# x read by channels, with 1/rms spread by products with ones, and x's squares in one go at the start

### What is the reference?

```python
def hybrid_layer(x, ...):
    mod = silu(c) @ w_ada + b_ada
    shift, scale, gate = split(mod, 3)
    h = rmsnorm(x, g_norm) * (1.0 + scale) + shift        # x: 4096 tokens x 1024 channels per core
    z = h @ w_in                                          # pv pg q k v gg a_low mg_pool mg_gla
    log_a = log_sigmoid(a_low @ w_alpha_up + b_alpha) / 16
    ...                                                   # causal pooling, chunked gated linear attention
    merged = sigmoid(mg_pool) * (y_pool @ w_pool_out) + sigmoid(mg_gla) * (y_gla @ w_gla_out)
    return x + gate * (merged @ w_out)                    # then a last rmsnorm
```

### Which lines change?

From the second pair on, x is read a second time from a copy in which channels come first (x_t, laid out on the host). The transposes and the scaled copy of x are gone there. In their place VectorE puts 1/rms on the diagonal of two 128x128 bfloat16 matrices, high part and rest ("xd"), TensorE multiplies them by ones, which leaves 1/rms of every token on all partitions ("rb"), ScalarE copies it out, and VectorE multiplies each block of 128 channels by it and applies the modulation ("xc"). The next pair's first products wait for all eight blocks. In the first pair the squares of tiles 4 and 5 come ahead of the first transposes' evictions, which VectorE now does, and the loads of wal and w_up are issued after the second and third weight block and no longer first.

```diff
+            at.setdefault(56 + 5 * s, []).append(("xd", p + 1, s))
+        for a in range(2):
+            at.setdefault(73 + 20 * a, []).append(("rb", p + 1, a))
...
+        if p + 1 < NP and j in (1, 4, 7):
+            out.append(("xc", p + 1, j // 3))
...
+        if p + 1 < NP and i in (0, 2, 3, 5, 6):
+            out.append(("xc", p + 1, 3 + (0, 2, 3, 5, 6).index(i)))
...
 def all_stages():
     out = []
-    for a in range(2):
-        for s in range(4):
-            out += [("xs", 0, 4 * a + s), ("xm", 0, 4 * a + s)]
-        out += [("xb", 0, 4 * a + i) for i in range(4)]
+    for s in range(8):
+        out += [("xs", 0, s), ("xm", 0, s)]
+        if s == 5:
+            out += [("xb", 0, i) for i in range(4)]
+    out += [("xb", 0, 4 + i) for i in range(4)]
...
+        xrb = [view(r_w, 8192 + 2048 * a, (T,), F32) for a in range(2)]
+        dhi = view(r_w, 12288, (4, 128), BF16)
+        dlo = view(r_w, 13312, (4, 128), BF16)
+        xch = [view(r_w, 14336 + 4096 * i, (2 * T,), F32) for i in range(2)]
+        xjunk = view(r_w, 22528, (D,), BF16)
...
+                elif st == "rb":
+                    pe.wait_ge(S["x_lo"], 8 * (p - 1) + 4 * i + 4)
+                    pe.matmul(bk(key), lhsT=ones[:, :], rhs=dhi.rearrange("p a b -> p (a b)"), start=True, stop=False)
+                    pe.matmul(bk(key), lhsT=ones[:, :], rhs=dlo.rearrange("p a b -> p (a b)"), start=False, stop=True).then_inc(S["rb_ps"], 1)
...
-                        pe.wait_ge(S["xb_sb"], 8 * p + 4 * i + 4)
+                        pe.wait_ge(S["xb_sb"], 8 * p + 8)
...
-                    act.activation(out=xn[i], in_=xt[i % 2] if p else x0[i], func=AF.Square, accum_out=xss[:, i:i + 1]).then_inc(S["x_sq"], 1)
-                elif st == "xb" and p == 0:
-                    a, kp = divmod(i, 4)
-                    act.wait_ge(S["xb_ps"], n)
-                    act.copy(out=hT[a][:, 2 * kp:2 * kp + 2, :], in_=bk(key).bitcast(BF16).rearrange("p (k t) -> p k t", k=2)).then_inc(S["xb_sb"], 1)
+                    if p and i:
+                        act.wait_ge(S["x_sq"], n - 1)
+                    act.activation(out=xjunk if p else xn[i], in_=xt[i % 2] if p else x0[i], func=AF.Square, accum_out=xss[:, i:i + 1]).then_inc(S["x_sq"], 1)
+                elif st == "rb":
+                    act.wait_ge(S["rb_ps"], n - 2)
+                    act.copy(out=xrb[i], in_=bk(key)).then_inc(S["rb_sb"], 1)
...
-                    dve.tensor_scalar(out=xn[i], in0=xt[i % 2] if p else x0[i], scalar1=xrs[:, i:i + 1], scalar2=None, op0=ALU.mult).then_inc(S["x_xn"], 1)
-                elif st == "xb" and p:
+                    dve.tensor_scalar(out=xn[i], in0=x0[i], scalar1=xrs[:, i:i + 1], scalar2=None, op0=ALU.mult).then_inc(S["x_xn"], 1)
+                elif st == "xb" and p == 0:
                     a, kp = divmod(i, 4)
                     dve.wait_ge(S["xb_ps"], n)
+                    dve.tensor_copy(out=hT[a][:, 2 * kp:2 * kp + 2, :], in_=bk(key).bitcast(BF16).rearrange("p (k t) -> p k t", k=2)).then_inc(S["xb_sb"], 1)
+                elif st == "xd":
+                    dve.wait_ge(S["x_rs"], n)
+                    if i == 4 or (i == 0 and p > 1):
+                        dve.wait_ge(S["rb_ps"], 2 * (p - 1) + i // 4)
+                    dve.tensor_scalar(out=dhi[:, i % 4, :], in0=ident[:, :], scalar1=xrs[:, i:i + 1], scalar2=None, op0=ALU.mult).then_inc(S["x_hi"], 1)
+                    dve.wait_ge(S["x_hi"], n - 8)
+                    dve.scalar_tensor_tensor(out=dlo[:, i % 4, :], in0=ident[:, :], scalar=xrs[:, i:i + 1], in1=dhi[:, i % 4, :], op0=ALU.mult, op1=ALU.subtract).then_inc(S["x_lo"], 1)
+                elif st == "xc":
+                    dve.wait_ge(xc_in[i % 2], 16 * (4 * (p - 1) + i // 2 + 1))
+                    dve.wait_ge(S["rb_sb"], 2 * p)
                     dve.wait_ge(S["mgg_ps"], 16 * p)
-                    pT = bk(key).bitcast(BF16).rearrange("p (k t) -> p k t", k=2)
-                    for kk in range(2):
-                        k = 2 * kp + kk
-                        m = dve.tensor_scalar(out=hT[a][:, k, :], in0=pT[:, kk, :], scalar1=g1c[:, k:k + 1], scalar2=shc[:, k:k + 1], op0=ALU.mult, op1=ALU.add)
+                    for a in range(2):
+                        m = dve.tensor_tensor(out=hT[a][:, i, :], in0=xch[i % 2][:, a * T:(a + 1) * T], in1=xrb[a], op=ALU.mult)
+                    m.then_inc(S["x_raw"], 1)
+                    dve.wait_ge(S["x_raw"], n - 8)
+                    for a in range(2):
+                        m = dve.tensor_scalar(out=hT[a][:, i, :], in0=hT[a][:, i, :], scalar1=g1c[:, i:i + 1], scalar2=shc[:, i:i + 1], op0=ALU.mult, op1=ALU.add)
                     m.then_inc(S["xb_sb"], 1)
...
-            pool.wait_ge(S["dve_zero"], 2)
-            pool.dma_start(out=wal[:, :, 0:16], in_=wal_d).then_inc(S["wal_in"], 16)
-            for g in range(4):
-                pool.dma_start(out=w_up[32 * g:32 * g + 16, :], in_=wup_d).then_inc(S["wup_in"], 16)
...
                         issue_head(2)
+                        if i == 3:
+                            pool.wait_ge(S["dve_zero"], 2)
+                            pool.dma_start(out=wal[:, :, 0:16], in_=wal_d).then_inc(S["wal_in"], 16)
+                            for g in range(4):
+                                pool.dma_start(out=w_up[32 * g:32 * g + 16, :], in_=wup_d).then_inc(S["wup_in"], 16)
...
+            def load_channels(p, k):
+                sp.dma_start(out=xch[k % 2], in_=xt_d[p, k]).then_inc(xc_in[k % 2], 16)
...
+                    load_channels(p + 1, 0)
+                    load_channels(p + 1, 1)
...
+                elif st == "xd" and i + 2 < 8:
+                    sp.wait_ge(S["x_sq"], n)
                     load_x(p, i + 2)
+                elif st == "xc" and i + 2 < 8:
+                    sp.wait_ge(S["x_raw"], n - 8)
+                    load_channels(p, i + 2)
...
+        m["x_t"] = f(m["x"].reshape(NP, 2 * T, 8, 128).transpose(0, 2, 3, 1))
```

More of the change, by code:

```diff
@@ L27 @@
 COPIES = ("pv0", "pv1", "wo0", "wo1")
-PER = dict(xb=8, al=2, up=8, v=16, q=8, k=8, gg=16, pv=16, pg=16, mgp=16, wpo=16, mgg=16, wgo=16, wo=16,
+PER = dict(xb=8, rb=2, al=2, up=8, v=16, q=8, k=8, gg=16, pv=16, pg=16, mgp=16, wpo=16, mgg=16, wgo=16, wo=16,
            kt=8, sc=8, ot=8, o=8, d=8, fold=16, ga=2, ada=8)
@@ L95, in middle @@
             at.setdefault(54 + 5 * s, []).append(("xs", p + 1, s))
-            at.setdefault(56 + 5 * s, []).append(("xm", p + 1, s))
+            at.setdefault(56 + 5 * s, []).append(("xd", p + 1, s))
+        for a in range(2):
+            at.setdefault(73 + 20 * a, []).append(("rb", p + 1, a))
     out = []
@@ L109, in back @@
             out.append(("wog", 0, 8 + j))
-        if p + 1 < NP and j % 2:
-            out.append(("xb", p + 1, j // 2))
+        if p + 1 < NP and j in (1, 4, 7):
+            out.append(("xc", p + 1, j // 3))
     first = [g for s in range(4) for g in rows_out(p, s)]
@@ L114, in back @@
         out += [("wgo", p, 8 + i)] + first[i]
-        if p + 1 < NP and i % 2:
-            out.append(("xb", p + 1, 4 + i // 2))
+        if p + 1 < NP and i in (0, 2, 3, 5, 6):
+            out.append(("xc", p + 1, 3 + (0, 2, 3, 5, 6).index(i)))
     return out
@@ L180, in build_nc @@
     x_d = din("x", [NTOK, D])
+    xt_d = din("x_t", [NP, 8, 128, 2 * T])
     cols_d = din("cols", [128, 36])
@@ L236, in build_nc @@
         ident = sb("ident", [128, 128], BF16)
+        ones = sb("ones", [128, 128], BF16)
         trimask = sb("trimask", [128, 128], BF16)
@@ L303, in build_nc @@
         names = ["cols_in", "bc_in", "wal_in", "wup_in", "wg_in", "pool_set", "dve_set", "dve_zero", "sc", "scb", "colsum",
-                 "x_sq", "x_var", "x_rs", "x_xn", "adac", "mod", "ln", "scan", "dec", "edge",
+                 "x_sq", "x_var", "x_rs", "x_xn", "x_hi", "x_lo", "x_raw", "adac", "mod", "ln", "scan", "dec", "edge",
                  "h_in", "h_out", "l_out", "wsum", "fix", "psw", "pl", "yp", "v_act", "g_up", "s_bf", "sq", "var", "rs", "on",
@@ L318, in build_nc @@
         x_in = [es.enter_context(nc.semaphore(f"x_in{j}")) for j in range(8)]
+        xc_in = [es.enter_context(nc.semaphore(f"xc_in{j}")) for j in range(2)]
         r_in = [es.enter_context(nc.semaphore(f"r_in{j}")) for j in range(NYO + 5)]
@@ L348, in taken @@
                     eng.wait_ge(S["g_up"], n_of(old))
+                elif old[0] == "rb":
+                    eng.wait_ge(S["rb_sb"], n_of(old) - 2)
                 elif old[0] != "v":
@@ L421, in _ @@
                     if p:
-                        pe.wait_ge(S["xb_sb"], 8 * p + 4 * (s // 4) + 4)
+                        pe.wait_ge(S["xb_sb"], 8 * p + 8)
                     for k in range(8):
@@ L520, in _ @@
                     if p:
-                        act.wait_ge(S["xb_ps"], 8 * p + 8)
+                        act.wait_ge(S["xb_sb"], 8 * p + 8)
                     act.copy(out=alT[i], in_=bk(key)).then_inc(S["al_sb"], 1)
@@ L794, in _ @@
```

(11 more changed lines are left out.)

### What did one profiled run look like?

How to read it: one execution, slowest core, us unless ns; L and a number is a source line. 1 busy time by engine, 2 the same in 40 slices (tenths; PEclk the granted TensorE clock), 3 DMA queues, 4 the chain that set the end, 5 groups by cost and what they waited for, 6 DMA issues and landing times.

```text
span 1269.1 us, 22089 instructions; the slowest of 8 cores (1266.0 to 1269.1 us)
## 1 busy us (share of the span) xinstructions
PE 1223.7 (96%) x6576; PEld 599.2 (47%) x6576; DVE 607.8 (48%) x992; ACT 500.4 (39%) x1062; POOL 353.9 (28%) x534
## 2 busy tenths in 40 slices
PE   1899999999999999999999999999999999999997
PEld 1445554454444455454444454545444445555443
DVE  3453565446573146362565226544357324635135
ACT  4162445342154445534035344544215444542402
POOL 6000344214420045221431015421342004521043
PEclk9999999999999999999999999999999999999999
DMA  9996822796379314752178633454237931383103
GB/s 207 169 169 108 185 36 67 152 197 147 78 189 219 84 34 68 147 136 84 34 174 178 179 67 67 76 142 117 67 72 188 217 73 34 68 183 67 67 1 133
DMA packets 29504, 148.47 MB, mean 117 GB/s; under 512 B 4368, under 2 KB 4560, under 8 KB 18384
## 3 DMA queue, kind: packets, MB, share of 16 engines
q0 software_dynamic: 12544, 78.22, 37.3%
q1 hardware_dynamic: 16848, 68.84, 16.1%
HBM read 204.29 MB, written 20.97 MB: 177 GB/s over the span
## 4 chain that ended last, share of the span: by engine, by line
PE 91%; DMA 4%; DVE 1%; POOL 1%; issue 1%; ACT 0%; POOLq 0%; DVEq 0%; ACTq 0%; SPq 0%
PE ps L368 66%; PE ps L465 9%; PE ps L424 8%; DMA yp<-w_ada 3%; PE ps L500 1%; PE ps L487 1%; PE ps L488 1%; PE ps L494 1%; DMA rw<-x 1%; PE ps L393 1%; POOL t L874 1%; PE ps L442 1%; PE ps L417 1%; PE ps L477 1%; PE ps L471 1%
## 5 line engine op out<-in xcount | busy, mean ns | idle before, releaser
L368 PE MATMUL ps<-hT,slot 128*128 128x512 bf16 x2944 | 652.7, 379 | 1.1 <-ACT t L586 0.9
L368 PEld LDWEIGHTS ps<-hT,slot 128*128 128x128 bf16 x2944 | 285.5, 98 | 329.1 <-issue 2.4
L797 POOL DMA_DIRECT2D slot<-w_blocks x70 | 43.1, 616 | 403.8 <-PE ps L368 285.7
L465 PE MATMUL ps<-slot,t 128*128 128x512 bf16 x512 | 119.8, 379 | 3.3 <-POOL t L874 3.3
L368 PE MATMUL ps<-sgg,slot 128*128 128x512 bf16 x512 | 117.7, 379 | 0.0
L368 PE MATMUL ps<-yp,slot 128*128 128x512 bf16 x512 | 113.9, 379 | 0.0
L424 PE MATMUL ps<-slot,hT 128*128 128x512 bf16 x456 | 104.9, 379 | 0.0
L874 POOL TENSOR_TENSOR t<-t,tmp 128x512 bf16<-128x512 bf16 x64 | 76.4, 1195 | 100.7 <-DVE tmp L773 100.7
L617 ACT ACTIVATE junkf<-yo 128x1024 bf16<-128x1024 f32 x27 | 28.4, 1052 | 141.4 <-DVE yo L785 141.4
L685 DVE TENSOR_TENSOR rqk<-ps,rw 128x512 bf16<-128x512 f32 x64 | 44.2, 691 | 82.8 <-PE ps L368 57.7
L752 DVE SCALAR_TENSOR_TENSOR G_f<-G_f,decay,ps 128x256 f32<-128x256 f32 x128 | 53.0, 477 | 61.3 <-PE ps L494 61.2
(11 more groups left out here) (123 smaller groups left out, 1321.7 us busy)
## 6 DMA issues: line engine op xcount, KB each, us to landing
slot<-w_blocks POOLq DMA_DIRECT2D x70, 1024.0 KB, 11.7
rw<-x SPq DMA_DIRECT2D x29, 512.0 KB, 7.9
yo<-x SPq DMA_DIRECT2D x27, 512.0 KB, 6.9
y<-yo SPq DMA_DIRECT2D x27, 512.0 KB, 5.6
slot<-wscr SPq DMA_DIRECT2D x12, 1024.0 KB, 5.2
y<-rw SPq DMA_DIRECT2D x5, 512.0 KB, 2.7
rv<-x SPq DMA_DIRECT2D x4, 512.0 KB, 7.9
rqk<-x SPq DMA_DIRECT2D x4, 512.0 KB, 12.7
```

The costliest lines, as they stand in the source:

```text
L368: m = pe.matmul(bk(key), lhsT=slot[:, k, j * 128:(j + 1) * 128], rhs=rhs3[:, k, :], start=(k == 0), stop=(k == 7))
L465: m = pe.matmul(bk(key), lhsT=t1[s // 4][:, k, (s % 4) * 128:(s % 4 + 1) * 128], rhs=sl[:, k, :], start=(k == 0), stop=(k == 7))
L797: pool.dma_start(out=slots[num[(p, b)] % NSLOT][:, :, :].rearrange("p k n -> p (k n)"), in_=wb_d[WROW[b]]).then_inc(slot_in["cast", num[(p ...
```

### How long did it take before?

| | before |
|---|---|
| median of three runs | 1271.28 us (1271.06 to 1271.84) |
| the profiled execution, its span | 1270.67 us, 1269.1 us on the slowest core |
| PE (TensorE) busy | 1223.7 us, 96% |
| DVE (VectorE) busy | 607.8 us, 48% |
| ACT (ScalarE) busy | 500.4 us, 39% |
| POOL (GpSimd) busy | 353.9 us, 28% |
| chain that ended last | PE 91%, DMA 4%, of it w_ada 3% |
| longest waits of PE | 28.2 us in 2 times for VectorE's scaled x, L649 |

### What was predicted before the run?

TensorE was taken to bound the kernel away from the start, transfers the start; 1271.3 us less 8 saved in the pairs plus 14 lost at the start gave 1277 us, range 1264 to 1284.

### Did it help?

Change in run time: +2.0%.

The changed kernel takes 1297.8 us (1296.86 to 1299.41) against 1271.56 us before: ratio 1.0205, 95% interval 1.0191 to 1.0219, 26 us slower. Runs in which the cores of one die show a lower granted clock are left out, and where that was so of the second die in every run, the slowest of the first four cores is compared.

What follows compares the result with a forecast made beforehand.

Steps and rivals of the forecast that it cites:

- the start: Before the first low-rank product: w_ada shares the engines with x, so that product comes about 14 us late.
- the step on the pairs: Pairs two to four: transposes removed, two pairs of 512-column products added per pair, VectorE's blocks fit; net 8 us saved.
- x was less late than forecast: At the start: seven x tiles and the first weight block put the last x tile near 44 us, not 20.
- the last transposes: At the start: they were to begin near 48 us instead of 31.8.
- the way from there to the low-rank product: From the last transposes' start to the low-rank product: 25.4 us before, said to shrink by little.
- wal, which landed at 68 us as forecast: At the start: wal, behind two weight blocks, was to land near 68 us, just before the low-rank product.
- how large a turn is: Transfers at the start: the two queues were said to alternate packet by packet, read from g_final's 35.6 us beside weight blocks.
- The removed transposes: Pairs two to four: 24 groups at 0.45 us save 10.8 us, added products cost 2.7 us; net 8 us saved.
- a channel block of 2.2 us: VectorE in the pairs: about 2.2 us per channel block, an estimate, said to fit between its evictions.

### Why was the prediction wrong?

The forecast was slower, 1277 us, made of 14 us lost at the start and 8 us saved in the pairs. The kernel took 1297.8 us. The direction was right, the start was right in its mechanism and nearly in its size, and the step on the pairs failed: 16 us were lost there. The low-rank product below is TensorE's product of hT with wal; the first one ends the start. The kernels with one edit are compared by the slowest of the first four cores, which took 1268.8 us before and 1293 to 1295 us changed.

- **The start: about 14 us were forecast, 10.9 were measured at the first low-rank product (68.2 against 57.2 us) and 12.6 at the second.** The mechanism was that w_ada, no longer behind wal's small packets, shares the engines with x. It held: four x tiles that took 12.7 us to land (the median of four) took 26.4, and the last was squared at 38.4 us. With only the loads of wal and w_up moved, the kernel before went from 1268.8 to 1279.4 us; with only these put back in front, the changed kernel fell to 1285.6 us, its last x tile there at 20.3 us. The sizes within it were off, and two errors partly cancelled. x was less late than forecast (44 us), so the last transposes came 9.8 us late and not 16. But the way from there to the low-rank product did not shrink by 2 us; it grew by 1.1, because wal, which landed at 68 us as forecast, now came last: TensorE waited 3.6 us for it on the slowest core, and 9.6 us on one core of a second profile. The traces show that the two queues share the engines, not how large a turn is; the Trainium skill, DMA: Bandwidth & Descriptors, section Queues, rings and completion order, states that each engine takes turns between the queues it has work for, a packet at a time.
- **The removed transposes: 8 us net were forecast, and they exist.** One group displaced 0.45 us of the product stream. With 1/rms read from PSUM, a core took 1208.4 us from the first low-rank product to the end against 1211.8 before, although it waited 3.5 us more for the adds and 1.7 us for the last block.
- **The step that failed: that a channel block of 2.2 us fits between VectorE's evictions.** This is the main cause of the missed size. Undisturbed, a block took 2.0 us (1.28 and 0.74), so the estimate of its work was good; beside GpSimd's adds it took 3.0 us, against 0.99 us for the eviction it replaces. Even the short block did not quite fit: before, TensorE waited 3.3 us in all for the adds, and with blocks of 2.0 us 6.8 us. All evictions go through VectorE in order, so in the changed kernel the adds came late: TensorE waited 13.7 us for them instead of 3.3, and 5.5 us for the last block. The forecast had no term for what comes behind a wait either: on the slowest core every wait of 2.9 us or more was followed by slow products (eight took 3.57 us instead of 1.89 at a granted clock of 0.50), about 9 us in all. Low-rank product to end: 1227.8 us instead of the 1204 that the forecast implied. Without the multiplication, and with every transfer kept, the time was 1276.4 us instead of 1293 to 1295.
- **What made the block so long:** two multiplications with both inputs in SBUF took 1.28 us when GpSimd was idle and 2.25 us when an add was running. With one input in PSUM they took 1.28 us beside the same adds, and the kernel 1283.4 us instead of 1293 to 1295, though two ScalarE copies a pair went as well and six banks were left for the rest. That agrees with what the Trainium skill, SBUF — State Buffer, section SBUF: two separate sides, describes: VectorE with two SBUF inputs and a GpSimd operation that reads SBUF take a shared port pair in turn, for a whole instruction.
- **Not in the forecast: the second read of x.** On some cores the last block landed up to 2.3 us after VectorE was ready for it. With both causes undone the kernel took 1275.0 us, 22.2 us less than as changed on the same chip, yet 4.4 us above the one before. Its four cores on which x came late took 1270.3 to 1272.6 us, the other four 1263.5 to 1265.7, less than any core in the profiled execution before (1266.0 to 1269.1).

The main causes of the 26 us are thus two: the move of the small weights' loads (10.6 us alone, 8 to 10 us regained by putting them back), and the channel blocks on VectorE, slowed beside GpSimd's adds (10 to 12 us of it gone by reading one operand from PSUM). For the 4.4 us that remain the traces point to the late last block and to slow products behind waits; no run shows it.

### What carries over to other kernels?

When work moves from TensorE to an engine that evicts in order, do not compare its length with that engine's free time over the stage. Follow the one chain that must be done by the stage's next wait, here product, eviction, add, next product, and price the new work beside whatever runs on the partner engine. Where a VectorE operation with two inputs runs next to GpSimd work, try it with one operand in PSUM; here that took 1.28 us and not 2.25. Before a small transfer is moved back in a queue, look at what stands behind it: it may be holding bulk weights off a more urgent load, and its own use may come before its turn.

### What was unexpected of the hardware?

- Two VectorE multiplications took 2.25 us beside one GpSimd add (which took 1.41 us, 1.16 when alone), and 3.11 us in another place of the changed kernel; with a PSUM operand 1.28 us.
- A wait cost TensorE more than its length, but not every time. In the changed kernel eight products took 3.57 us instead of 1.89 behind a wait of 5.43 us, 3.46 us behind one of 2.94 us, and 1.90 behind one of 1.31 us. With both causes undone, behind the same wait of 3.51 us one core ran on at full clock (granted 1.00, eight products in 1.89 us) and another at a mean granted clock of 0.68 (eight in 2.52 us, the next eight in 2.98). So the length of the wait alone does not decide it.
- 32 KB of small packets took 17.2 us beside x, and meanwhile all transfers together ran at about 300 GB/s, most of it x; with w_ada in their place all together ran at about 210 GB/s, shared between x and w_ada.
